# When the residual x is loaded, and over which chunks the queries' x tiles are split

**Profile.** How to read it: one execution, slowest core, us unless ns; L and a number is a source line. 1 busy time by engine, 2 the same in 40 slices (tenths; PEclk the granted TensorE clock), 3 DMA queues, 4 the chain that set the end, 5 groups by cost and what they waited for, 6 DMA issues and landing times.

```text
span 997.8 us, 16020 instructions; the slowest of 8 cores (982.3 to 997.8 us)
## 1 busy us (share of the span) xinstructions
PE 938.4 (94%) x6576; PEld 912.9 (91%) x6576; DVE 649.7 (65%) x939; ACT 508.8 (51%) x797; POOL 313.8 (31%) x200
## 2 busy tenths in 40 slices
PE   3999999999999999999999969797998999999995
PEld 3999999999999999999999869797998888889995
DVE  4978394672852844736628795355885877878694
ACT  5923725436337245254362553454654765756571
POOL 1436083452452522624524440000102252433000
PEclk9999999999999999999999989899998999999998
DMA  9613033234242332312312467985278667455561
GB/s 257 201 63 105 22 98 104 75 96 106 74 101 71 94 95 75 106 53 71 99 53 81 140 221 121 231 277 169 71 271 244 223 208 248 175 212 211 177 246 43
DMA packets 44406, 139.44 MB, mean 140 GB/s; under 512 B 4835, under 2 KB 12332, under 8 KB 34988
## 3 DMA queue, kind: packets, MB, share of 16 engines
q1 hardware_dynamic: 33552, 123.33, 38.6%
q0 software_dynamic: 1840, 6.85, 3.9%
q10 hardware_dynamic: 8940, 8.23, 2.7%
HBM read 134.82 MB, written 7.76 MB: 143 GB/s over the span
## 4 chain that ended last, share of the span: by engine, by line
PE 83%; DVE 8%; DMA 4%; ACT 2%; issue 2%; POOL 0%; ACTq 0%; DVEq 0%
PE ps L459 41%; PE ps L500 19%; PE ps L493 10%; PE ps L446 8%; DMA raw<-in_w_a 2%; DMA wraw<-in_w_b 2%; PE ps L585 2%; DVE wsp L1163 1%; DVE xl L963 1%; PE ps L604 1%; DVE cv L971 1%; PE ps L595 1%; ACT wsp L734 1%; DVE cv L1076 0%; DVE h L1072 0%
## 5 line engine op out<-in xcount | busy, mean ns | idle before, releaser
L459 PE MATMUL ps<-xh,qsp 128*128 128x342 f32 (+1 forms) x2048 | 385.7, 311 | 18.5 <-DVE xl L963 17.1
L459 PEld LDWEIGHTS ps<-xh,qsp 128*128 128x128 f32 x2048 | 330.5, 189 | 20.5 <-issue 14.6
L357 POOL TENSOR_TENSOR qsp<-raw,qsp 128x512 fp32r<-128x512 f32 x128 | 212.9, 1671 | 317.6 <-ACT qsp L677 316.2
L459 PE MATMUL ps<-xl,qsp 128*128 128x342 f32 (+1 forms) x1024 | 235.1, 311 | 0.0
L1163 DVE TENSOR_TENSOR wsp<-wraw,wsp 128x2048 fp32r<-128x2048 f32 x72 | 165.8, 2305 | 62.2 <-ACT wsp L734 61.7
L734 ACT ACTIVATE wsp<-wraw 128x2048 fp32r<-128x2048 f32 x70 | 133.9, 1914 | 111.9 <-PE ps L500 64.5
L459 PEld LDWEIGHTS ps<-xl,qsp 128*128 128x128 f32 x1024 | 177.8, 189 | 0.0
L677 ACT ACTIVATE qsp<-raw 128x512 fp32r<-128x512 f32 x128 | 78.3, 625 | 190.1 <-PE ps L459 148.5
L493 PE MATMUL ps<-yh,wsp 128*128 128x258 f32 x768 | 147.5, 293 | 17.7 <-DVE wsp L1163 10.7
L493 PEld LDWEIGHTS ps<-yh,wsp 128*128 128x128 f32 x768 | 125.2, 198 | 19.2 <-DVE wsp L1163 11.3
L500 PE MATMUL ps<-xq,wsp 128*128 128x260 f32 x1024 | 134.1, 290 | 5.7 <-DVE xq L1232 5.7
(11 more groups left out here) (190 smaller groups left out, 870.6 us busy)
## 6 DMA issues: line engine op xcount, KB each, us to landing
wraw<-in_w_b SPq DMA_DIRECT2D x72, 1024.0 KB, 6.0
raw<-in_w_a SPq DMA_DIRECT2D x125, 256.0 KB, 2.9
xland<-in_x_t SPq DMA_DIRECT2D x16, 513.0 KB, 15.3
raw<-in_w_ri SPq DMA_DIRECT2D x16, 256.0 KB, 2.6
bias_blk<-bias_row ACTq DMA_DIRECT2D x8, 512.0 KB
biasb<-bias_blk POOLq DMA_DIRECT2D x4, 1024.0 KB, 8.6
x<-in_x_t POOLq DMA_DIRECT2D x1, 2064.0 KB, 37.2
y_t<-gs ACTq DMA_DIRECT2D x14, 129.0 KB, 3.2
```

Of the source, the lines that this page charges most:

```text
L357: pool.tensor_tensor(lo, raw[:, n % RAWQ, :], hi.bitcast(F32), ALU.subtract).then_inc(S["w_split"], 1)
L459: op = pe.matmul(ps[:, bank + g, 0:c.stop - c.start], qsp[:, RANK[x] % NQ, wp, k % QK, :], (xh, xl)[xp][:, k, c], start=(k == 0 and n == 0 ...
```

**Timings so far.**

| what | value |
|---|---|
| time, median of 3 runs | 998.33 us (997.19 to 1003.2) |
| profiled execution, its own time | 999.69 us |
| span of its slowest core (core 5) | 997.8 us |
| spans of cores 0 to 7 | 991.9, 982.7, 987.5, 994.3, 985.2, 997.8, 993.0, 982.3 us |
| TensorE busy (span of core 5) | 938.4 us (94%) |
| VectorE, ScalarE, GpSimd busy | 649.7, 508.8, 313.8 us |
| chain that ended last, by engine | PE 83%, DVE 8%, DMA 4%, ACT 2%, issue 2% |
| DMA over the span | 139.44 MB, mean 140 GB/s |

**Computes.**

```python
def rglru_layer(x, ...):
    ...
    y = h.astype(x.dtype) * jax.nn.silu(gate)
    out = y @ w_out                                   # "first projection"
    return x + rmsnorm(out, g_post), new_conv, h[:, -1]   # needs the residual x

def trunk(x, ...):
    ...
            if j == 0:
                k, v = shared_kv(x, kv_norm, w_kv)    # rmsnorm(x, g_kv) @ w_kv
            x = swa_layer(x, k, v, k_past, v_past, b_norm_pre[j], ...)

def swa_layer(x, k, v, ...):
    xn = rmsnorm(x, g_pre)
    q, gate = jnp.split(xn @ w_qg, 2, axis=-1)        # queries and gates
    ...
```

**Modification.** The queries' x tiles, which were made in groups of 4, 3, 3, 3 and 3 in the fourth to the eighth chunk of keys and values, are made in groups of 4, 6 and 6 in the fourth to the sixth. The load of the residual x also waits until six chunks of the first projection have been used.

```diff
-XQ_TILES = [range(0), range(0), range(0), range(0, 4), *[range(n, n + 3) for n in range(4, KT, 3)]]
+XQ_TILES = [range(0), range(0), range(0), range(0, 4), range(4, 10), range(10, KT), range(0), range(0)]
...
         pool.wait_ge(S["y_ready"], 2 * BLOCKS)
         pool.wait_ge(S["stage_lo"], 3)
+        pool.wait_ge(S["c_used"], 6)
         pool.dma_start(x1[:], t["x_t"][:, :, T0:NT]).then_inc(S["xres_in"], 16)
```

**Outcome.** Run time went down by 1.4%.

| | before | after |
|---|---|---|
| time, median of 10 runs | 998.8 us | 985.39 us |
| profiled execution, its own time | 999.69 us | 985.16 us |
| span of the slowest core | 997.8 us (core 5) | 983.3 us (core 2) |
| span of core 5 | 997.8 us | 976.7 us |

The ratio is 0.9862, with a 95% interval of 0.9847 to 0.9878: the kernel is 1.4% faster.

A forecast was written before the change was run, and what follows sets the result against it. The prediction took TensorE to bound the kernel except in a few stalls, two of them touched. For core 5, 9.6 + 4.6 to 6.3 = 14 to 16 us off, so 984 us, range 977 to 992.

The forecast's parts named there:

- The first stall: Output projection: loading residual x slows weight chunks; asking after six chunks takes 9.6 us off core 5, 0 off cores 1 and 7.
- The second stall: Before the queries' first product, TensorE idles 5.73 us on every core; making xq tiles earlier gains 4.6 to 6.3 us.
- the turning of the values: Early in the query phase TensorE needs all values scaled before turning them; about 1.1 us of waiting returns.
- Which core sets the time: At the kernel's end, core 5 still sets the time after the change, with the other cores ending below it.
- the cores that hardly stalled: Cores with little stall in the output projection keep only the second gain and end near 977 us, below core 5.
- The reserve: Output projection: x lands near 661 us, before its need at about 683 us, leaving the weights some 10 us of slack.

**Why the prediction was right, and what it mis-sized.**

**Main cause.** The kernel is 13.4 us faster (985.39 us from 998.8 us) because two stalls of TensorE are gone, and each was removed by one half of the change: the waits for weights while x was in flight (6.4 us on core 5 after 608 us, and then a lower clock), and the 5.73 us before the first query product on every core. With the later load of x alone the kernel took 990.06 us against 998.61 us, 8.6 us less. With the split of the x tiles alone it took 992.12 and 994.7 us, 5.2 us less on average. The sum is 13.8 us.

**The first stall, forecast at 9.6 us on the slowest core: mechanism right, size nearly so.** The prediction said that x, in flight for 37 us from 604 us on, starves the weight chunks on the slow cores, and that asking for it after six chunks lets the two rings of four chunks fill first. Core 5's matmuls between 612 and 655 us rose from 280 to 361, which is the forecast 9.6 us. Its x took 58.2% of the 16 DMA engines' time before, and 59.5% in its new place. The load itself took as long as before (36.5 us on core 5, 37.2 us before). Asking for x after three chunks brought the stall back (311 matmuls on the slowest core, 990.5 to 993.7 us), and asking after twelve made x late by 6.7 to 7.9 us on four cores (991.6 to 993.9 us in four of five runs). With the later load alone the kernel gained 8.6 us.

**The second stall, forecast at 4.6 to 6.3 us on every core: right.** The 5.73 us before the first query product went, 1.11 us returned one chunk later at the turning of the values, as forecast, and the split alone gained 5.2 us in the mean of two runs. In the trace the step from the last product of keys and values to the first of the queries became 5.8 to 5.9 us shorter. The stage behind it holds the returned 1.11 us, and yet on the four cores without a further wait it became 0.5 to 1.1 us shorter. The likely reason is the clock, which stayed up: the granted clock in 740 to 760 us on core 5 is 1.00, against 0.83 before, where it was 0.50 (1.2 GHz) from 753 to 756 us, right behind the 5.73 us of idling. The Trainium skill, page "TensorE: Matmul & The Clock Gate", Part 1, says that the slow clock is the default and that activity lifts it; this case's rows agree, with 1.00 where TensorE kept busy and 0.83 where it had idled.

**Which core sets the time: wrong.** The prediction kept core 5 as the slowest and let the cores that hardly stalled end near 977 us. In the profiled execution core 5 ended at 976.7 us, 21.1 us earlier than before, and the slowest were core 2 (983.3 us) and core 4 (983.2 us). Of the cores that hardly stalled, core 7 ended at 977.1 us as forecast, but core 1 at 981.5 us, hardly earlier than its 982.7 us. Three things were missed.

- The opening of the first projection has a wait for the second weight chunk. On core 5 before the change it was 4.28 us and ended at 591.8 us, when x had not even been asked for. The change does not touch it, and it sits on other cores from one execution to the next: on cores 0, 3, 5 and 6 before, on cores 1, 4 and 6 after. There the first projection took 99.5 us, where the others took 94.5 to 96.2. So core 5 lost this wait by chance, 4.3 us beside the forecast gains.
- The query stage of cores 1, 4 and 6 became longer by 1.4 to 3.8 us. Weights come late there beside 2 MB of bias and the stores of keys and values, but that these are the cause is not shown. With the second bias load put off, the longest such stage was 171.5 us instead of 174.4 us, and the time stayed the same (983.67 to 989.17 us); with the split of the x tiles alone it was 171.4 us without touching the bias.
- Core 2's first projection began at 587.7 us, at least 4.1 us behind all others. That is before anything that the change moves, and its cause is open. It accounts for 6.2 of the 6.6 us by which core 2 ended after core 5.

That the predicted 984 us lies so near the measured time is therefore in part luck. The two stalls and their sizes were right, but the sum was done for core 5, whose own gain was much larger, and the cores that now end last lie where that sum had put core 5.

**The reserve, forecast at some 10 us: too large.** The prediction gave the weights some 10 us of slack once x was asked for later. A weight chunk is ready when VectorE has made its low half. On core 5 the low half of the chunk that TensorE started at 665.7 us was ready at 660.8 us, and on core 2 that of 671.9 us at 668.0 us, so 4.9 and 3.8 us were left. TensorE did not wait, but the margin is half of what was forecast. The starts are an estimate: the end of that chunk, which released ScalarE (671.44 and 677.61 us), less the 5.76 us from one such release to the next. The ready times are the ends of VectorE's rows.

**What to carry to other kernels.**

A large load that is needed late should be asked for when the rings of weights are full, and not as soon as its buffer is free. Its own duration did not shrink here (37.2 and 36.5 us on core 5), but the same slow stretch then ate store instead of TensorE's time. Bound the place from both sides: early enough to land before its use, late enough that the next chunks are in. Where a consumer needs the last of many small pieces, put them before the last turn of the loop, and check which wait ends next (here the scaled values, 1.11 us). For the time of the slowest of several cores, do the sum for each core: a stall that some cores never had limits what removing it can bring.

**What was not expected of the hardware.**

The same 2064 KB load takes 22.7 to 37.2 us on different cores of one execution of the kernel before (cores 7 and 5), and with x after twelve chunks 32.6 to 33.8 us on cores 0 to 3 and 22.3 to 24.9 us on cores 4 to 7. Why some cores are slower was not settled. The busy share of the DMA engines does not tell how much they move: on core 5 it was 0.99 with 222 GB/s before and 1.00 with 196 GB/s after, on core 1 before the change 0.83 with 267 GB/s, all from 612 to 655 us. While x was in flight on core 5 before the change, its 2.11 MB took 58.2% of the engines' time, and 3.32 MB of weights took 31.6%: per byte x held them some three times as long, an estimate from these four numbers. The two differ in their queues and in their packets (some 4.0 KB against 7.4 KB, from the same rows), and no run separates the two.
